# A recurrent state step for eight samples, moved from stages of its own into the chunk stage in quarters

### What is the reference?

```python
def step(S, inp):
    r_t, d_t, k_t, v_t, kk_t, a_t = inp
    sa = jnp.einsum('bhij,bhj->bhi', S, -kk_t)
    S = S * d_t[:, :, None, :] + sa[..., None] * (kk_t * a_t)[:, :, None, :] + v_t[..., None] * k_t[:, :, None, :]
    return S, jnp.einsum('bhij,bhj->bhi', S, r_t)
```

### What was edited?

The three sample stages and the state-out stage go. Their work moves:

- the residual stream (slot 0) is stored to DRAM in the "low_rank" stage and loaded back in the head norm, so that slot 0 can hold S in the chunk stage;
- at the start of the chunk stage ACT gathers the six sample vectors (six copies of 128x64), PE turns them with six transposes, ACT copies them out; SP stores them to DRAM and loads them back one (sample, head) pair to a partition; S is loaded beside;
- DVE steps S in four quarters of its rows, 8 pieces each (9 instructions of 128x1024), 32 pieces in all. Three pieces go behind each TT*/1 take of the second and third pair, and two behind the first TT*/1 take of the fourth. POOL has no part in it;
- the prompt state's transposes, copies and store, and the sample output's load, transpose and copy, are put among the steps of the head norm.

```diff
@@ low_rank stage, SP
             for t in range(2):
                 load_tile(sp, t)
+            sp.dma_start(c.residual, c.slot(0)).then_inc(residual_out, 16)
+            sp.wait_ge(residual_out, 16)
...
-def sample_state(c):
...
@@ rwkv_chunks
+    S = c.flat(0)[:, 0:HD * HD].rearrange("p (i j) -> p i j", j=HD)
+    QUARTER = HD // 4
...
@@ SP
             sp.dma_start(table, io["consts"][:, lo:hi]).then_inc(table_in, 16)
+            sp.dma_start(S, io["state_wkv"][0].rearrange("b h i j -> (b h) i j")).then_inc(state_in, 16)
+            sp.wait_ge(vectors_moved, 2)
+            sp.dma_start(c.state_vectors.rearrange("n b (k e) -> (b k) n e", k=KT), vector_rows).then_inc(vectors_out, 16)
+            sp.wait_ge(vectors_out, 16)
+            sp.dma_start(vec, c.state_vectors.rearrange("n b (h d) -> (b h) n d", d=HD)).then_inc(vectors_in, 16)
...
+            sp.wait_ge(stepped, 4)
+            sp.dma_start(io["o_sample_wkv"][0].rearrange("b h i j -> (b h) i j"), S).then_inc(state_out, 16)
+            sp.wait_ge(mixed, 4)
+            sp.dma_start(c.state_outputs.rearrange("b (h d) -> (b h) d", d=HD), sample_out).then_inc(mixed_out, 16)
             sp.wait_ge(window_moved, 16)
+            sp.wait_ge(state_out, 16)
+            sp.wait_ge(mixed_out, 16)
@@ PE
+            pe.wait_ge(vectors_gathered, 6)
+            for n in range(6):
+                last = nc.tensor.transpose(c.bank[(7, 3)[n // 4]][0:HD, P * (n % 4):P * (n % 4) + P], gathered[:, n, :],
+                                           c.ident)
+            last.then_inc(vectors_turned, 1)
             pe.wait_ge(table_in, 16)
             for i, u, name in order:
+                if (i, u, name) == (0, 0, "T1"):
+                    pe.wait_ge(vectors_moved, 2)
@@ ACT
+            for n in range(6):
+                nc.scalar.copy(gathered[:, n, :].rearrange("p (b k) -> p b k", k=KT),
+                               vectors[n][:, :, TP:NT].rearrange("p k b -> p b k")).then_inc(vectors_gathered, 1)
+            act.wait_ge(vectors_turned, 1)
...
@@ DVE
+            def sample_step(piece):
+                q, step = piece // 8, piece % 8
+                rows = slice(QUARTER * q, QUARTER * q + QUARTER)
+                part = S[:, rows]
+                if piece == 0:
+                    dve.wait_ge(state_in, 16)
+                    dve.wait_ge(vectors_in, 16)
+                if piece:
+                    dve.drain()
+                if step == 0:
+                    tt(inner_1, part, key(4), ALU.mult)
+                if step == 1:
+                    nc.vector.tensor_reduce(sa[:, rows], inner_1, AX.X, ALU.add)
+                    tt(part, part, key(3), ALU.mult)
+                if step == 2:
+                    tt(inner_1, key(5), val(sa[:, rows]), ALU.mult)
+                if step == 3:
+                    tt(inner_2, key(1), val(vec[:, 2, rows]), ALU.mult)
+                if step == 4:
+                    tt(part, part, inner_1, ALU.subtract)
+                if step == 5:
+                    tt(part, part, inner_2, ALU.add).then_inc(stepped, 1)
+                if step == 6:
+                    tt(inner_1, part, key(0), ALU.mult)
+                if step == 7:
+                    nc.vector.tensor_reduce(sample_out[:, rows], inner_1, AX.X, ALU.add).then_inc(mixed, 1)
...
                 if stem in ("T", "TT"):
                     take(dve, i, u, name, lambda p: tt(block_of(i, u, stem), block_of(i, u, stem), p, ALU.add))
+                if stem == "TT" and u == 1 and i >= 1:
+                    for piece in islice(pieces, 3 if i < 3 else 2):
+                        sample_step(piece)
...
-def rwkv_state_out(c):
...
@@ rwkv_finish, SP (behind the two constant loads)
+            sp.dma_start(sample_rows, c.state_outputs.rearrange("b (k e) -> (b k) e", k=KT)).then_inc(sample_in, 16)
+            sp.dma_start(c.slot(0), c.residual).then_inc(residual_in, 16)
+            sp.wait_ge(state_moved, 2)
+            sp.dma_start(io["o_prompt_wkv"][0, 0].rearrange("h i j -> i h j"),
+                         rows.rearrange("i (h j) -> i h j", j=HD)).then_inc(state_out, 16)
+            sp.wait_ge(residual_in, 16)
+            sp.wait_ge(state_out, 16)
@@ rwkv_finish, PE
+            for k in range(KT):
+                last = nc.tensor.transpose(c.bank[6 + k // 4][0:HD, P * (k % 4):P * (k % 4) + P], Z[:, k, :], c.ident)
+            last.then_inc(state_turned, 1)
             pe.wait_ge(centring, 1)
             for x in range(len(steps) + 2):
+                if x == KT:
+                    pe.wait_ge(sample_placed, 1)
...
+                if x == 4:
+                    pe.wait_ge(sample_in, 16)
+                    nc.tensor.transpose(SUMS[1][:, 0:HD], sample_rows, c.ident[0:HD, 0:HD]).then_inc(sample_turned, 1)
@@ rwkv_finish, DVE
+            for x in range(KT):
+                gate(x)
+                if x == 1:
+                    dve.wait_ge(state_turned, 1)
...
+                if x == 5:
+                    dve.wait_ge(sample_turned, 1)
...
```

158 lines of the change are left out of this document (40 added, 118 removed).

### Where does the old version spend its time?

One profiled execution on the slowest core, in us unless ns is written; L12 is line 12 of the kernel. 1 busy time (PEld: TensorE's weight loads), 2 busy tenths in 40 slices (PEclk: granted clock), 3 DMA queues, 4 the chain that ended last, 5 costly groups with the idle time before them and its releaser, 6 DMA issues. The chain is left out here.

```text
span 2631.3 us, 44731 instructions
## 1 busy us (share of the span) xinstructions
PE 2152.0 (82%) x17491; PEld 1407.7 (53%) x17491; DVE 903.4 (34%) x1751; ACT 488.9 (19%) x1119; POOL 459.1 (17%) x530
## 2 busy tenths in 40 slices
PE   3899728997964999958858688889999996499994
PEld 2678628996653333326747455545555575233333
DVE  4654374442322122121221466534345213112123
ACT  1321001222001111100000155533334201011110
POOL 0143022220002233320000233300000000333321
PEclk7999969999785999978868699999999996699996
DMA  2398221000234799912132210065555726399952
GB/s 68 112 294 272 72 117 53 4 4 7 56 69 177 308 384 388 373 76 72 48 99 64 58 38 1 1 205 166 181 174 170 226 64 212 104 397 373 377 235 102
DMA packets 240414, 408.16 MB, mean 155 GB/s; under 512 B 56762, under 2 KB 194267, under 8 KB 214212
## 3 DMA queue, kind: packets, MB, share of 16 engines
q1 hardware_dynamic: 194292, 350.21, 37.4%
q0 software_dynamic: 38656, 50.83, 6.3%
q10 hardware_dynamic: 7264, 4.36, 0.6%
HBM read 499.60 MB, written 79.44 MB: 220 GB/s over the span
## 5 line engine op out<-in xcount | busy, mean ns | idle before, releaser
L1633 PE MATMUL banks<-slots,work 128*64 128x512 f32 x1536 | 343.3, 600 | 0.1
L402 PE MATMUL banks<-slots,work 128*128 128x260 f32 x1152 | 260.1, 390 | 5.0 <-DMA work<-in_w_kv 2.1
L2572 PE MATMUL banks<-slots 128*128 128x508 f32 x512 | 249.0, 601 | 8.7 <-ACT work L2672 7.4
L402 PEld LDWEIGHTS banks<-slots,work 128*128 128x128 f32 x1152 | 223.2, 194 | 41.5 <-issue 6.1
L1633 PEld LDWEIGHTS banks<-slots,work 128*64 128x64 f32 x1536 | 106.5, 138 | 203.1 <-issue 201.8
L979 PE MATMUL banks<-slots 64*64 64x64 f32 x5632 | 189.3, 223 | 21.9 <-POOL slots L1039 7.0
L979 PEld LDWEIGHTS banks<-slots 64*64 64x64 f32 x5632 | 185.6, 140 | 23.7 <-POOL slots L1039 11.0
L660 PE MATMUL banks<-slots,work 128*128 128x260 f32 x768 | 175.4, 387 | 4.9 <-DMA z_state<-in_consts 4.5
L1659 PE MATMUL banks<-slots,work 128*64 128x512 f32 x768 | 175.3, 598 | 3.6 <-DVE work L1711 3.6
L2643 DVE COPY slots<-banks 64x256 f32<-64x256 f32 x256 | 109.3, 427 | 168.3 <-PE banks L2477 164.0
L660 PEld LDWEIGHTS banks<-slots,work 128*128 128x128 f32 x768 | 145.6, 191 | 33.5 <-issue 5.7
(11 more groups left out here) (404 smaller groups left out, 2986.6 us busy)
## 6 DMA issues: line engine op xcount, KB each, us to landing
slots<-in_moe_wgate SPq DMA_DIRECT2D x64, 1024.0 KB, 14.4
slots<-in_moe_wup SPq DMA_DIRECT2D x64, 1024.0 KB, 16.5
slots<-in_moe_wdown SPq DMA_DIRECT2D x64, 1024.0 KB, 12.9
sample_cache_rows<-in_cache_kv POOLq DMA_DIRECT2D x128, 256.0 KB
slots<-in_cache_kv SPq DMA_DIRECT2D x256, 128.0 KB, 2.2
slots<-sample_cache_rows SPq DMA_DIRECT2D x32, 512.0 KB, 5.8
slots<-sample_cache_rows SPq DMA_DIRECT2D x64, 256.0 KB, 5.9
slots<-expert_result_rows SPq DMA_DIRECT2D x8, 1024.0 KB, 6.9
```

The costliest lines, as they stand in the source:

```text
L402: last = nc.tensor.matmul(c.pair[u][0:out_rows, s, :], ring[u][:, k, :], x[:, k, HALF * s:HALF * s + HALF], start=(k == 0), stop=(k == kt ...
L1633: last = mm(c.bank[v][SEAT * j:SEAT * j + SEAT, :], xt[v][:, k, SEAT * j:SEAT * j + SEAT], weights.gate_up_of[2 * s + j][:, k], start=(k = ...
L2572: last = mm(HIDDEN[:, 0:KVH * NCMP_S], s.w1[:, u // NB, j, :], s.xt[u % 2][:, :, j % 8, first:first + NCMP_S], start=(j == 0), stop=(j == 15))
```

### How fast was the old version?

| what | value |
|---|---|
| median of three runs | 2630.5 us |
| the profiled execution | 2632.92 us, its span 2631.3 us |
| mean granted TensorE clock | 0.893 |
| PE busy | 2152.0 us, 82% of the span |
| DVE, ACT, POOL busy | 903.4, 488.9, 459.1 us |

### What happened to the run time?

Run time went down by 2.3%.

| | before | changed |
|---|---|---|
| median, lowest to highest of four runs, us | 2630.58, 2628.91 to 2636.48 | 2572.45, 2567.89 to 2575.39 |
| the profiled execution, us | 2632.92 | 2573.32, its span 2571.7 |
| mean granted TensorE clock | 0.893 | 0.902 |

The ratio of the times is 0.9774, its 95% interval 0.9752 to 0.9795: 58.1 us less. The forecast was 2570 us in a range of 2562 to 2579.

A forecast was written before the change was run, and what follows sets the result against it. DVE and DMA round trips set the sample stages' length, PE the chunk pairs'. Terms: -66.0 + 4.9 + 0.5 + 1.5 - 1.5 + 0.3 = -60.3 us, from the 2630.5 median to 2570 us, range 2562 to 2579.

The forecast's parts named there:

- The sample stages, -59.7 us: Ahead of the chunk stage: its first DMA, the mask table, moves forward 59.7 us; opening costs 0, at most 0.5.
- The state-out stage, -6.3 us: Between the last Z and the head norm: without a stage between, the head norm begins 6.3 us earlier.
- The waits for Z-0, +4.9 us: Behind TT1/1: PE waits for Z-0's take, 2.9 us in the second pair, 2 in the third, 0 in the fourth.
- LT/0 at the crossings, +0.5 us: Crossings into the next pair: DVE's pieces leave 0.15 us before LT/0; 0.5 us for both, bounds 0 and 3.
- The clock behind the new waits, +1.5 us: Behind two new PE waits of about 2 us: lower clock costs 1.5 us, bounds 0 to 3.
- The clock at the stage's start, -1.5 us: Chunk stage's first products: PE's clock 1.00 instead of 0.69, a gain of 1.5 us, bounds 0 and 3.
- The head norm, +0.3 us and nothing for the clock: Head norm: one more PE transpose adds 0.3 us; clock effect taken as 0, from -5 to +3.
- No waits: Rival: DVE's pieces fit wholly or the head norm gains by its clock, 2563 us; chance 0.16.
- the clock swings: Rival: waits in pairs 2 to 4 lower PE's clock for longer, LT's chain late, 10 to 15 us more, 2582; chance 0.12.
- The gaps aren't gaps: Rival: all 36 DVE instructions lie on PE's path, 2608 us; chance 0.05.
- sets 2 to 5: DVE piece groups after the first in a pair: sets 2 and 3 cost 0, sets 4 and 5 are close at LT/0.
- The slower case: Rival: new waits keep PE at half clock in the second and third pair, +107 us, 2677 us; chance 0.01.

The follow-up runs named there:

- The run with reductions: Changed kernel with each of DVE's 36 sample-step instructions made a one-operand reduction over 1024 elements, the samples' result left out; 2572.79 us.
- the warm start: Changed kernel plus eleven unused 128x128 products on PE at the chunk stage's start, during its waits for ACT's copies and the mask table; 2578.36 us.
- the state-out stage alone: Kernel before with only the state-out stage removed, its transposes, copies and store put into the head norm, sample stages kept; 2620.4 us, ratio 0.9953.

### Why was the prediction right, point by point?

- **The sample stages, -59.7 us.** Right. The table is the first DMA behind the projections, and the stages' 59.7 us are gone. The six copies (1.33 us) and transposes (0.84 us) end at 308.4, before the table is there. The table itself takes 0.5 us longer from issue to first product than before (3.63 against 3.14 us), which was the bound that I gave and not the value. It is no fixed cost: the other profiles of the changed chunk stage have 3.03 to 3.59 us.
- **The state-out stage, -6.3 us.** Right: 6.63 us of passage are 0.27, and the transposes lie in the wait for the constants.
- **The waits for Z-0, +4.9 us.** Right, 4.5, and for the reason given: the joins stretch the two-operand instructions. The Trainium skill ("SBUF — State Buffer", section "SBUF: two separate sides") says that a VectorE instruction with two SBUF inputs contends with a GpSimd instruction that reads SBUF, and that a reduction doesn't. The run with reductions agrees: 1.22 us and not 2.16 beside the same joins. Without this term's stretch the forecast would have been 3.3 us lower.
- **LT/0 at the crossings, +0.5 us.** Nothing came: DVE was free 0.28 and 0.21 us before the product, near the 0.15 us that I had worked out, and 0.19 us in the other two profiles' first crossing.
- **The clock behind the new waits, +1.5 us.** In the profile of the result 0, in the mean of six profiles 1.9. The size was right and the picture too simple: it comes behind some of these waits and not behind others.
- **The clock at the stage's start, -1.5 us.** Wrong. The step that failed is "before the change the chunk stage began at 0.69 of the clock, while at 308.8 to 317 it was 1.00". In that window PE was busy for 6.06 of 8.2 us; in the changed stage PE first waits for ACT's copies, has 0.84 us of transposes, and waits 1.37 us for the table, and the products run at 0.50 and 0.53 until 316. LT/0 came 2.09 us behind the first product, as long as before (2.10). With a full clock, in the warm start, LT/0 came 0.84 us sooner, so the term was also sized too large: its own rows, 2.1 us where 1.0 would do, give 1.1, and not 1.5. What of the 0.84 us lasts to the end of the pair no run shows.
- **The head norm, +0.3 us and nothing for the clock.** Its length is 49.3 against 48.9, its clock 0.64 against 0.63. Right, though the changed kernel's two other profiles have 51.9 and 49.0 us, so a term of 0.3 us can't be told there.
- **The rivals.** "No waits" and "the clock swings" would have given 2563 and 2582 us. The changed kernel's single runs come near both ends (2561.7 to 2580.6), its median lies between them. "The gaps aren't gaps" is what the run with all pieces in one place looks like, at 2607.7 us; in the changed kernel PE has no new wait above 0.3 us behind sets 2 to 5. The slower case, half clock through two pairs, had nothing for it in any profile: those pairs' clocks were 0.95 to 1.00 wherever the sets were spread. (One reason against it was misread: the first pair did not hold 0.97 before the change, it had 0.93.) The Trainium skill ("TensorE: Matmul & The Clock Gate", section "HAM oscillation — how this bites in real kernels") tells of a kernel that fell back at every K-tile behind a DMA wait; here the fall came behind 7 of 12 such waits, for a part of 7 us each time, and not for a block.

By rows the second stretch adds up: -59.7 and -6.4 for the stages, +4.5 for Z-0, +0.5 for the table, -0.4 for the low clock of 7.0 instead of 7.4 us, together -61.5, against -61.3 measured. The hit is in part luck. Inside this stretch the gain of 1.5 us at the start and the two costs of 1.5 and 0.5 us, none of which came in this profile, nearly cancel. And the first stretch and the last, which the change leaves alone, moved by -2.9 and +4.2 us.

What stays open: why the state-out stage alone gave 11.8 us and not 6.3, where all of the change together gave 58.1 and not more than forecast; what PE's idle time without a releaser in the first pair is; where the gain of the warm start goes; and what decides in a given run whether the clock falls behind a wait of 2 us.

### What carries over to other kernels?

Work of an idle engine can be put beside the busy one, and what it costs is read at its place in the queue, not from the busy shares: for each take that stands behind the added work, find the product that needs its bank or its result, and compare the two times. One place earlier (behind TT1/0, not TT1/1) the same 5 us of work cost nothing; all in one place it cost 43.7 us of wait. Where POOL and DVE both read two operands from SBUF, check what meets what, since one such meeting stretched 1.22 us to 2.16.

Compare versions that differ by a fifth of a per cent by the waits that the edit should change, before believing totals. Find out first, from two or three profiles of the same code, which waits repeat: those for Z-0 did to 0.1 us, that for L1034 went from 2.9 to 4.1 us. And follow a wait to its end: it can grow, as in the warm start, only because the waiting engine came sooner.

### What was not expected of the hardware?

- The runs of the same code differ by more than the 0.2% that I had taken as the bound of what can be told: 2625.2 to 2638.5 us before, 2561.7 to 2580.6 us for the changed kernel, 0.5 and 0.7%. In the chunk stage of the changed kernel the difference is the low clock, 7.0 to 12.6 us in four pairs of the same instructions; behind the head norm the same code took 1936.2 to 1947.6 us.
- The same wait of PE (2.6 or 1.9 us) was followed by a clock below 1.00 in 7 of 12 places, and waits under 1 us, or none, in 0 of 10.
- In the first pair PE stood idle for 4.3 to 9.2 us in the profiles, with nothing in them that it waited for; the three later pairs have at most 0.8 us of it together.
- The joins suffer as DVE does: two joins take 2.50 us beside reductions and 3.48 beside two-operand instructions of DVE.
